# Router logits of the last tile without root and shift, evictions by bank, and one matmul for the block experts

## What was changed

The h2 of the last tile is now made in two steps. VectorE first writes x1 * gs2 (gs2 is norm2_g * (1 + scale2)) without root and shift; this is what TensorE turns and multiplies with the router weights. VectorE takes tile 1's top four meanwhile, then h2 = that * root + shift. The last tile's logits are the product times the row's root plus `crow`. `crow` is shift2 @ router_w, made by sixteen TensorE instructions behind the last attention output, and copied by ScalarE ahead of its last squares and roots of the mixer, plus router_b. The turned rows are evicted bank by bank in two instructions, and router and next turn wait for the halves. The expert of each block is counted with one block per partition, 128x32 compared and summed, and a matmul with the identity spreads the 48 results over all partitions; before, 8 blocks were counted ahead of the loop and 40 more in its second step.

```
...
@@ -218,6 +218,7 @@
         stage = routing[:, 256:512].rearrange("p (c t e) -> p c t e", c=2, t=NT)
         ones_b = sb("ones_b", [P, P], BF16)
         tri_b = sb("tri_b", [P, P], BF16)
+        crow = sb("crow", [P, NE])
         egf = sb("egf", [P, MAXBLK])
         egi = sb("egi", [P, MAXBLK], U32)
         bendi = sb("bendi", [P, NE + 2], U32)
@@ -225,7 +226,7 @@
         gcol = sb("gcol", [P, MAXBLK])
         cur_out = sb("cur_out", [P, 1], U32)
         cur_tok = sb("cur_tok", [P, 1], U32)
-        cmp_be = view(48, 20 * NE).rearrange("p (b e) -> p b e", b=20)
+        cmp_be = view(48, NE)
 
         ps = ctx.enter_context(nc.psum_tensor("ps", [P, 8, 512], F32))
 
@@ -638,6 +639,8 @@
                     act.wait_ge(s["v_convE"], 1)
                     square(2 * (i - 14), 2)
                     square(2 * (i - 14) + 1, 2)
+            act.wait_ge(s["m_crow"], 1)
+            nc.scalar.activation(crow[:], ps[:, 7, 0:NE], ACT.Copy).then_inc(s["a_crow"], 1)
             for t in range(NT):
                 act.wait_ge(s["v_sguE"], 4 if t < 2 else 8)
                 if t == NT - 1:
@@ -649,9 +652,10 @@
             act.wait_ge(s["t_rows2"], 1)
             nc.scalar.activation(gs2_row.rearrange("p (b n) -> p b n", b=2), ps[:, 6:8, :], ACT.Copy).then_inc(s["a_rows2"], 1)
             def h2T_evac(t):
-                act.wait_ge(s["t_h2T"], t + 1)
-                nc.scalar.activation(colsT[:, :, part(t)], ps[:, 6:8, :].rearrange("p b (c q) -> p (b c) q", c=4),
-                                     ACT.Copy).then_inc(s["a_h2T"], 1)
+                for j in range(2):
+                    act.wait_ge(s["t_h2T"], 2 * t + j + 1)
+                    nc.scalar.activation(colsT[:, 4 * j:4 * j + 4, part(t)], ps[:, 6 + j, :].rearrange("p (c q) -> p c q", c=4),
+                                         ACT.Copy).then_inc(s["a_h2T"], 1)
 
 
             act.wait_ge(l_be, 96)
@@ -671,7 +675,8 @@
                 if t == NT - 1:
                     h2T_evac(t - 1)
                 act.wait_ge(s["v_x1"], t + 1)
-                nc.scalar.activation(rows[:, t, :], x1[:, t, :], ACT.Square, accum_out=st[:, 128 + t:129 + t]).then_inc(s["a_ss"], 1)
+                nc.scalar.activation(gated if t == NT - 1 else rows[:, t, :], x1[:, t, :], ACT.Square,
+                                     accum_out=st[:, 128 + t:129 + t]).then_inc(s["a_ss"], 1)
                 own_root(st[:, 132 + t:133 + t], st[:, 128 + t:129 + t], D, NT + 16 + t + 1)
                 if t == 0:
                     act.wait_ge(s["t_rows2"], 2)
@@ -773,7 +778,6 @@
             high_w1(0, 2, e_first, off=1)
             step(0, last_y=False, tail=False, off=1, begin=NRING)
             step(1, last_y=False)
-            act.wait_ge(s["v_blocks"], 1)
             with act.Fori(2, last_b + 1) as g:
                 step(g)
             load_w2(last_b, expert(last_b))
@@ -1019,7 +1023,11 @@
             def route(t):
 
                 dve.wait_ge(s["m_lg"], t + 1)
-                V.tensor_tensor(lg[:, t, :], ps[:, t % 2, NE * t:NE * t + NE], rb_sb[:], ALU.add).then_inc(s["v_lg"], 1)
+                if t == NT - 1:
+                    V.scalar_tensor_tensor(lg[:, t, :], ps[:, t % 2, NE * t:NE * t + NE], st[:, 132 + t:133 + t], crow[:],
+                                           ALU.mult, ALU.add).then_inc(s["v_lg"], 1)
+                else:
+                    V.tensor_tensor(lg[:, t, :], ps[:, t % 2, NE * t:NE * t + NE], rb_sb[:], ALU.add).then_inc(s["v_lg"], 1)
                 dve.wait_ge(s["v_lg"], t + 1)
                 link(V.max(v8[:, t, :], lg[:, t, :]))
                 link(V.max_index(i8[:, t, :], v8[:, t, :], lg[:, t, :]))
@@ -1051,15 +1059,26 @@
                 link(V.tensor_tensor(gated, po, gate1, ALU.mult))
                 V.tensor_tensor(x1[:, t, :], x1[:, t, :], gated, ALU.add).then_inc(s["v_x1"], 1)
                 dve.wait_ge(s["v_x1"], t + 1)
-                dve.wait_ge(s["a_sd"], 9 + t)
-                link(V.reciprocal(st[:, 132 + t:133 + t], st[:, 132 + t:133 + t]))
-                if t == 0:
-                    dve.wait_ge(s["a_rows2"], 2)
-                h2 = rows[:, t, :]
-                link(V.scalar_tensor_tensor(h2, x1[:, t, :], st[:, 132 + t:133 + t], gs2_row, ALU.mult, ALU.mult))
-                V.tensor_tensor(h2, h2, sh2_row, ALU.add).then_inc(s["v_h2"], 1)
-
-            for t in range(1, NT):
+                h2, root_t = rows[:, t, :], st[:, 132 + t:133 + t]
+                if t == NT - 1:
+                    V.tensor_tensor(h2, x1[:, t, :], gs2_row, ALU.mult).then_inc(s["v_gx"], 1)
+                    route(1)
+                    dve.wait_ge(s["a_sd"], 9 + t)
+                    link(V.reciprocal(root_t, root_t))
+                    dve.wait_ge(s["t_h2T"], 2 * t + 2)
+                    dve.wait_ge(s["v_gx"], 1)
+                    V.scalar_tensor_tensor(h2, h2, root_t, sh2_row, ALU.mult, ALU.add).then_inc(s["v_h2"], 1)
+                else:
+                    dve.wait_ge(s["a_sd"], 9 + t)
+                    link(V.reciprocal(root_t, root_t))
+                    if t == 0:
+                        dve.wait_ge(s["a_rows2"], 2)
+                    link(V.scalar_tensor_tensor(h2, x1[:, t, :], root_t, gs2_row, ALU.mult, ALU.mult))
+                    V.tensor_tensor(h2, h2, sh2_row, ALU.add).then_inc(s["v_h2"], 1)
+
+            dve.wait_ge(s["a_crow"], 1)
+            link(V.tensor_tensor(crow[:], crow[:], rb_sb[:], ALU.add))
+            for t in range(2, NT):
                 route(t)
 
             dve.wait_ge(s["m_cnt"], 1)
@@ -1069,25 +1088,21 @@
             link(V.tensor_tensor_scan(bend, cst[:, C_ONES:C_ONES + NE], nblk, 0.0, ALU.mult, ALU.add))
             link(V.tensor_tensor(bstart, bend, nblk, ALU.subtract))
 
-            def block_experts(lo, hi):
-                n = hi - lo
-                link(V.tensor_tensor(cmp_be[:, 0:n, :], bend[:, None, :].to_broadcast([P, n, NE]),
-                                     cst[:, C_IOB + lo:C_IOB + hi, None].to_broadcast([P, n, NE]), ALU.is_le))
-                link(V.tensor_reduce(egf[:, lo:hi], cmp_be[:, 0:n, :], AX.X, ALU.add))
-                link(V.tensor_scalar(egf[:, lo:hi], egf[:, lo:hi], float(NE - 1), None, ALU.min))
-                return V.tensor_copy(egi[:, lo:hi], egf[:, lo:hi])
-
-            block_experts(0, FIRST_BLKS)
+            link(V.tensor_scalar(cmp_be, bend, cst[:, C_P:C_P + 1], None, ALU.is_le))
+            link(V.tensor_reduce(st[:, 149:150], cmp_be, AX.X, ALU.add))
+            V.tensor_scalar(st[:, 150:151], st[:, 149:150], float(NE - 1), None, ALU.min).then_inc(s["v_own"], 1)
             V.tensor_copy(bendi[:, 0:NE], bend)
             V.tensor_scalar(bendi[:, NE:NE + 1], bend[:, NE - 1:NE], 1.0, None, ALU.subtract)
             link(V.tensor_scalar(bendi[:, NE + 1:NE + 2], bend[:, NE - 1:NE], 2.0, None, ALU.subtract))
-            dve.wait_ge(s["g_bf"], 6)
-            V.memset(st[:, 158:159], 0.0).then_inc(s["v_tables"], 1)
-
             dve.wait_ge(s["m_rank"], 1)
             link(V.scalar_tensor_tensor(pos, bstart[:, None, :].to_broadcast([P, NT, NE]), float(P),
                                         ps[:, 3, 0:NT * NE].rearrange("p (t e) -> p t e", t=NT), ALU.mult, ALU.add))
             link(V.tensor_tensor(pos, pos, memb, ALU.mult))
+            dve.wait_ge(s["m_own"], 1)
+            V.tensor_copy(egi[:], ps[:, 4, 0:MAXBLK])
+            link(V.tensor_copy(egf[:], ps[:, 4, 0:MAXBLK]))
+            dve.wait_ge(s["g_bf"], 6)
+            V.memset(st[:, 158:159], 0.0).then_inc(s["v_tables"], 1)
             dve.wait_ge(s["v_tables"], 1)
 
             def one_hot(g):
@@ -1180,9 +1195,6 @@
                         swiglu(g)
                     if k == 4:
                         table(g + 1)
-                    if k == 5 and not tail:
-                        link(block_experts(FIRST_BLKS, FIRST_BLKS + 20))
-                        block_experts(FIRST_BLKS + 20, MAXBLK).then_inc(s["v_blocks"], 1)
                     if k == 7 and tail:
                         low_a(g)
                 if tail:
@@ -1205,7 +1217,6 @@
             dve.wait_ge(st_x1, 16 * NT)
             step(0, tail=False, off=1, begin=NRING)
             step(1)
-            dve.wait_ge(s["v_blocks"], 1)
             with dve.Fori(2, last_b + 1) as g:
                 step(g)
             swiglu(last_b + 1)
@@ -1435,28 +1446,39 @@
 
             def h2_turn(t):
 
-                pe.wait_ge(s["v_h2"], t + 1)
+                if t == NT - 1:
+                    pe.wait_ge(s["v_gx"], 1)
+                else:
+                    pe.wait_ge(s["v_h2"], t + 1)
                 if t == 0:
                     pe.wait_ge(s["a_rows2"], 2)
-                else:
-                    pe.wait_ge(s["a_h2T"], t)
                 for k in range(KC):
+                    if k % 4 == 0 and t:
+                        pe.wait_ge(s["a_h2T"], 2 * t - 1 + k // 4)
```

(26 more changed lines are left out.)

## What the kernel has to compute

```
x = x + gate1 * (mixed @ w_out)                    # x1
h = rmsnorm(x, norm2_g) * (1 + scale2) + shift2    # h2
logits = h @ router_w + router_b                   # 512 x 32
top_vals, top_idx = lax.top_k(logits, 4); gates = softmax(top_vals)
# assignments sorted by expert, each expert's rows padded to blocks of 128
pad_end = cumsum(padded sizes)
block_expert = min(searchsorted(pad_end, arange(n_blk) * 128, side='right'), 31)
x = x + gate2 * experts(h)                         # per block: clamped SwiGLU with w1[e], w2[e]
out = rmsnorm(x, final_norm_g)
```

## Where the time went without the edit

| what | value |
|---|---|
| median of 3 runs | 1580.84 us (1575.53 to 1582.7) |
| the profiled execution | 1576.38 us, span 1574.6 us |
| granted TensorE clock, mean | 0.975 |
| PE (matmul) busy | 1492.0 us, 95% |
| DVE busy | 1391.4 us, 88% |
| ACT busy | 1024.8 us, 65% |
| POOL busy | 246.4 us, 16% |
| DMA | 499.46 MB, 317 GB/s |
| chain that ended last | PE 86%, DVE 7%, DMA 4% |

### Its profile

One profiled execution on the slowest core, in us unless ns is written; L12 is line 12 of the kernel. 1 busy time (PEld: TensorE's weight loads), 2 busy tenths in 40 slices (PEclk: granted clock), 3 DMA queues, 4 the chain that ended last, 5 costly groups with the idle time before them and its releaser, 6 DMA issues.

```text
span 1574.6 us, 22197 instructions
## 1 busy us (share of the span) xinstructions
PE 1492.0 (95%) x6777; PEld 1172.5 (74%) x6778; DVE 1391.4 (88%) x1172; ACT 1024.8 (65%) x837; POOL 246.4 (16%) x136
## 2 busy tenths in 40 slices
PE   1899989689999999999999999999999999999997
PEld 1455577568888888888888888888888888888874
DVE  4398776689999999999999999999999999999995
ACT  1112654257777777777777777777777777777763
POOL 1010653001111111111111111111111111111110
PEclk9998969789999999999999999999999999999998
DMA  9962423588999995899999999999999996799973
GB/s 334 417 219 83 162 111 103 191 324 326 381 367 377 379 373 181 338 376 376 378 371 363 379 378 380 382 353 386 379 378 375 372 384 234 311 364 361 375 249 116
DMA packets 80627, 499.46 MB, mean 317 GB/s; under 512 B 11474, under 2 KB 12214, under 8 KB 27260
## 3 DMA queue, kind: packets, MB, share of 16 engines
q1 hardware_dynamic: 48908, 324.85, 50.6%
q10 hardware_dynamic: 19008, 138.42, 21.9%
q0 software_dynamic: 12688, 35.89, 9.4%
HBM read 482.85 MB, written 27.54 MB: 324 GB/s over the span
## 4 chain that ended last, share of the span: by engine, by line
PE 86%; DVE 7%; DMA 4%; issue 1%; ACT 1%; SPq 1%; DVEq 0%; ACTq 0%; POOLq 0%
PE ps L1581 31%; PE ps L1607 24%; PE ps L1584 16%; DMA w_slots<-in_w_mod 3%; DVE arena L873 3%; PE ps L1564 2%; PE ps L1575 2%; PE ps L1557 2%; PE ps L1310 2%; PE ps L1432 2%; PE ps L1313 1%; DVE arena L832 1%; PE ps L1346 1%; PE ps L1366 1%; DVE arena L1052 0%
## 5 line engine op out<-in xcount | busy, mean ns | idle before, releaser
L721 ACT ACTIVATE w_ring<-w_slots 128x2048 fp32r<-128x2048 f32 x272 | 518.1, 1917 | 227.0 <-PE ps L1584 137.0
L1136 DVE TENSOR_TENSOR w_ring<-w_slots,w_ring 128x2048 fp32r<-128x2048 f32 x272 | 616.4, 2287 | 28.1 <-ACT w_ring L721 24.0
L1581 PE MATMUL ps<-w_ring,xT 128*128 128x512 f32 x2176 | 554.3, 397 | 0.0
L1581 PEld LDWEIGHTS ps<-w_ring,xT 128*128 128x128 f32 x2176 | 405.1, 189 | 84.9 <-issue 0.3
L1607 PE MATMUL ps<-w_ring,aT 128*128 128x512 f32 x1632 | 380.6, 392 | 0.0
L1607 PEld LDWEIGHTS ps<-w_ring,aT 128*128 128x128 f32 x1632 | 305.0, 189 | 62.1
L1142 DVE TENSOR_TENSOR w_ring<-w_slots,w_ring 128x2048 fp32r<-128x2048 f32 x136 | 308.2, 2287 | 24.2 <-ACT w_ring L725 24.0
L1584 PE MATMUL ps<-w_ring,xT 128*128 128x512 f32 x1088 | 292.4, 390 | 0.7 <-DVE w_ring L1136 0.7
L725 ACT ACTIVATE w_ring<-w_slots 128x2048 fp32r<-128x2048 f32 x136 | 257.3, 1924 | 53.6 <-PE ps L1584 53.6
L1584 PEld LDWEIGHTS ps<-w_ring,xT 128*128 128x128 f32 x1088 | 204.5, 188 | 45.2 <-DVE w_ring L1136 1.6
L498 POOL DMA_INDIRECT ys_scratch<-arena,cur_out x33 | 89.6, 2717 | 827.9 <-ACT arena L716 752.0
(11 more groups left out here) (270 smaller groups left out, 1121.9 us busy)
## 6 DMA issues: line engine op xcount, KB each, us to landing
w_slots<-in_exp_w SPq DMA_DIRECT2D x260, 1024.0 KB, 11.6
w_slots<-in_exp_w ACTq DMA_DIRECT2D x132, 1024.0 KB, 6.9
w_slots<-in_w_mod SPq DMA_DIRECT2D x16, 1024.0 KB, 18.6
w_slots<-in_w_in SPq DMA_DIRECT2D x8, 1024.0 KB, 21.0
w_slots<-in_w_mod SPq DMA_DIRECT2D x16, 512.0 KB, 5.3
w_slots<-in_w_out SPq DMA_DIRECT2D x4, 1024.0 KB, 4.8
ys_scratch<-arena POOLq DMA_DIRECT2D x5, 512.0 KB, 7.5
arena<-in_x SPq DMA_DIRECT2D x1, 2048.0 KB, 14.9
```

The lines of the kernel that those rows point to most:

```text
L721: nc.scalar.activation(w_ring[:, (k + off) % NRING, HI, :], w1_slots[:, k, :], ACT.Copy).then_inc(h_w1, 1)
L1136: V.tensor_tensor(w_ring[:, r, LO, :], w1_slots[:, k, :], w_ring[:, r, HI, :].bitcast(F32), ALU.subtract).then_inc(d_w1, 1)
L1581: T.matmul(ps[:, n, :], xT[:, x, k, :], w_ring[:, r, HI, 512 * n:512 * n + 512], start=False, stop=False)
```

## Forecast, written ahead of the run

The prediction took TensorE as the bound from the loop's start, so gains or losses there carry to the end. Its terms, 5.0 - 3.7 - 1.0, gave 0.3 us more: 1581.0 us, range 1575.0 to 1587.0 us.

## Timing with the edit

Run time stayed within half a per cent, up by 0.2%.

The changed kernel takes 1581.56 us (median of 12 runs, 1578.64 to 1584.01), the kernel before 1579.67 us beside it (median of 12, 1575.53 to 1582.7). The ratio is 1.002, with a 95% interval of 1.0011 to 1.0029. That is 0.002 x 1580 = 3.2 us slower (1.7 to 4.6 us by the interval), a small loss, but clear of the noise. The two medians alone lie 1.89 us apart, inside that interval.

What follows compares the result with a forecast made beforehand.

Steps and rivals of the forecast that it cites:

- 5.0 us lost at the end of attention: End of attention: ScalarE waits for the row product, so the first turned rows come about 5 us later; cost 5.0 us.
- That nothing behind takes the 5 us back: Behind attention's end: output projections, remaining squares and GpSimd's loads shift with the first turned rows; no slack recovers the 5.0 us.
- The gain on the last logits: Last tile: TensorE's product ends ahead of VectorE, last logits come at 298.9 us instead of 302.58; 3.7 us gained.
- The step that failed: Last tile to the loop: any start TensorE gains at the loop carries to the end; the 3.7 us counted whole.
- The block experts: Loop's second step: 4.1 us of VectorE work go, but TensorE stood still only 0.7 to 1.1 us; 1.0 us gained.
- The strongest way to slower: End of attention: ScalarE's wait costs its full 5.7 us and VectorE meets GpSimd's subtractions once more; 1587 to 1589 us.

## Review

### Why the prediction came out as it did

The prediction was 1581.0 us, no change, as a sum of 5.0 us lost at the end of attention, 3.7 us gained on the last tile's logits and 1.0 us gained on the block experts. The changed kernel took 1581.56 us, 1.002 (1.0011 to 1.0029) of the kernel before. So it lies near the forecast and inside the range, but the range was 12 us wide, and the sum was 0.3 us where 3.2 us (1.7 to 4.6) were measured. One step of the sum failed.

**The main cause of the outcome is ScalarE's wait at the end of attention.** The copy of the new row stands ahead of ScalarE's last squares and roots of the mixer. ScalarE therefore stood still 7.61 us until TensorE had made the row, and only then did its square, a table load of 1.28 us and the root that the first normalisation needs. The first turned rows came 9.04 us behind the last attention output instead of 3.93 us: 5.11 us, forecast as 5.0. With the row product and its copy added alone to the kernel before, that distance was 9.04 us again and the ratio 1.0021 (1.001 to 1.0033). With only ScalarE's copy moved behind the first two roots, the changed kernel was faster than the one before, 0.9988 (0.9979 to 0.9997). TensorE's own 3.57 us for the row stayed in place there and still delayed the first turn by 1.16 us (2.01 us had been idle time), yet the last x1 came as early as before the change (71.37 and 71.19 us behind the last attention output): the following tiles wait for a load of x that GpSimd issues behind ScalarE's last square, 15.29 us behind the last attention output in the changed kernel, 10.09 us with the copy moved and 10.08 us before. Before the change the table load ran at 217.13 us, ahead of the last attention output at 219.01 us, in time that nobody waited for; the wait pushed it onto the path.

The page "TensorE: Matmul & The Clock Gate" of the Trainium skill, section "Architectural detail: the array is 16× 32×32, not 1× 128×128", says that ScalarE and VectorE take their instructions in strict first-in order. The trace agrees: ScalarE's square of the first tile, which needed nothing of the row, began at 225.19 us, right behind the copy.

**That nothing behind takes the 5 us back** was right. The last x1 addition came 6.18 us later than before, counted from the last attention output, and 5.34 us later with the row added alone. Some 0.7 us of the 6.18 are of that one execution. TensorE had stood still for 3.85 us and was then granted 0.50 (the 1.2 GHz level) for 6 us; from the end of that idle time to the last x1 it took 30.71 us. The kernel before, the one with the row added alone and the one with three weight loads behind the store were granted 0.72 to 0.74 in the same stretch, after 3.60 to 3.90 us of idle time, and took 30.01 to 30.02 us.

**The gain on the last logits** was forecast as 3.7 us and was 3.54 us in the changed kernel, 3.84 us or more where ScalarE's copy or the weight loads were moved as well. The forecast had VectorE alone as the bound, with TensorE's product well ahead. That was close to failing: the product on unscaled rows ran at 1.2 GHz, 3.59 us for sixteen instructions, and ended at 305.73 us, only 0.26 us ahead of VectorE, which came from tile 2's top four at 305.99 us. And VectorE's h2, which overwrites the rows that TensorE turns, stood still 0.36 us until that turn, 1.95 us at 1.2 GHz, was through; where the turn took 1.07 us, the logits came 0.3 us sooner. No run parts the eviction by bank from the new order of the last tile, so what it gives of the 3.54 us is not shown.

**The step that failed** is that this gain was carried whole to the loop's start. It reached the logits but not the first gather: the prediction left out the store of the last h2 tile, which the gather reads. In the changed kernel that store landed 10.59 us after its issue, behind 5 MB of expert weights that the same queue took up 5 to 8 us earlier; the median of the four h2 stores landed in 2.7 us. Counted from the last x1 addition it landed after 17.06 us, and in the kernel before after 17.3 us (issued at 295.81 us, and the longest landing of the four was 11.7 us: 307.5 us). So the store landed where it always had, while the list of rows came 3.6 us sooner. That VectorE now writes h2 later (the store goes out 6.47 us behind the x1 addition, not 5.61 us) did not matter: in all six measured kernels with five loads ahead of it, the store landed 17.9 to 19.1 us after the first of these loads was issued, whenever it was issued itself.

In the kernel before, the gather had some 1.1 us to spare, an estimate: GpSimd took 3.41 us from the landing to the gather in the changed kernel, and 307.5 + 3.41 = 310.9 us, where the gather came at 312.05 us and waited for VectorE's list. In the changed kernel the list was ready at 314.43 us, but GpSimd and ScalarE waited for the store, and the gather is 11.63 us behind the logits instead of 9.47 us, 2.16 of the 3.54 us gone. With three of the weight loads put behind the store, the longest landing was 3.0 us, the gather came 9.89 us behind the logits and the ratio was 1.0005 (0.9994 to 1.0015). With the copy moved as well, it was 0.9965 (0.9953 to 0.9978).

The page "DMA: Bandwidth & Descriptors" of the Trainium skill, section "Queues, rings and completion order", says that what SyncE issues lies in one row of rings, and that each DMA engine takes the descriptors of a ring in order. The trace agrees: a store of an h2 tile takes 2.7 us in the median, 3.0 us with two loads issued over 7 us ahead, and 8.2 to 11.7 us with five.

**The block experts** were forecast as 1.0 us, by the 0.7 to 1.1 us that TensorE stood still for VectorE in the second step. That was right in kind. The first two blocks' bias products came 1.33 us closer in the changed kernel, and 0.94 us with the new count alone, whose first gather also came 0.17 us sooner; its ratio was 0.9987 (0.9976 to 0.9999). 4.1 us of VectorE's work left the second step, and TensorE got back about what it had stood still for. Whether it is 1.0 or 1.3 us can't be told: among the six measured kernels with the new count the distance of the two blocks is 28.48 to 29.89 us, 30.60 us before.

The two timelines add up as follows, from the last attention output on: 5.11 us lost to the first turn, 1.07 us more to the last x1 (0.7 of them the clock), 3.54 us gained to the logits, 2.16 us lost to the gather, 0.19 us gained to the first block and 1.33 us gained to the second: 3.28 us. That is one execution of each kernel; the runs give 1.7 to 4.6 us.

The strongest way to slower, a second collision of VectorE with GpSimd, did not come: the one addition of 6.17 us stands in both timelines. The 5.7 us that this way put on ScalarE's wait had no working behind it, beside the 5.0 us of the sum; with 5.7 us and one more such addition (4.95 us longer than the usual 1.22 us) the prediction's own terms give 1580.84 + 5.7 - 3.7 - 1.0 + 4.95 = 1586.8 us, the low end of its 1587 to 1589 us.

### What to carry to other kernels

An in-order engine that is 65% busy can still set the end: before a wait is put in its program, look at what stands behind it in program order, and put a result that is wanted late behind the work that is wanted soon. When a path is cut by some microseconds, look at every other wait of the engine at its end, above all at stores that are read back. Here a store left about 1.1 us to spare and became the bound when 3.5 us were cut, and the loads issued ahead of it on its queue decided when it landed. Work taken from an engine in a loop gives back about what the bound engine stood still for (here 0.9 to 1.3 us), not its own length (4.1 us).

### What was not expected of the hardware

A store of an h2 tile (0.5 MB) landed after 3.0 us behind two loads of 1 MB on its queue, and after 8.2 to 11.7 us behind five. Behind five it landed 17.9 to 19.1 us after the first of them was issued, though the store itself was issued 6.9 to 9.7 us after it; so the queue's content, and not the store, sets when its data can be read back. Sixteen instructions with 128x128 weights and 32 columns took 3.57 to 3.62 us at the 1.2 GHz level and 1.87 us at 2.4 GHz. And 3.57 us of new work on TensorE, the engine that bounds the kernel as a whole, cost nothing measurable where it stood (the last x1 at 71.37 us instead of 71.19 us), while the wait ahead of one copy of 0.20 us on ScalarE cost 5.1 us.
